# Cached keys and values loaded in pairs of tiles: two slots of two tiles in place of four slots of one

## The chip, the cores and the metric

One core of a Trainium2 chip runs the whole program. The metric is the device time of one launch in microseconds.

## The reference, cut to what matters

One inference step of a two-layer trunk (model width 1024): differential attention and an MLP, then a shared key and value projection, forgetting attention and an MLP. It runs on a prompt of 1024 rows and on 8 decode streams of 16 new rows each, with 1024 cached rows per stream. The change touches only the attention of the decode streams, once per layer:

```python
# differential attention, one stream: k, v are the 1024 cached rows and the 16 new ones
s = einsum('qhmd,khmd->hmqk', q, k) * 64 ** -0.5     # 8 heads x 2 maps
p = softmax(s)
o = einsum('hqk,khe->qhe', p[:, 0] - lam * p[:, 1], v)
# forgetting attention: 16 heads, s + (c_q - c_k) with cumulative log-forget sums before the softmax
```

## The kernel before

The phases follow one another: dense projections, prompt attention, decode attention ("da"), output projection, MLP, and the same again for the second layer, whose decode attention is "db". `decode_attention` (called twice, with `fox` for the second layer) handles the 8 streams (NB) one after another. The cached rows of a stream are 8 tiles (CT) of 128 rows by 1024 columns, float32, 512 KB each, for keys and as many for values. SBUF holds four key tiles (`k_tiles`, KR = 4) and four value tiles (`v_tiles`, VR = 4).

TensorE (`stream`) works on the keys of stream b beside the values of stream b-1, in nine steps t = 0 to 8. `keys(b, t)` transposes key tile t (8 matmuls into two PSUM banks; ScalarE and VectorE copy them to `kT`, L1521 and L1460), `scores(b, t)` multiplies it with the queries, `probs` transposes the probabilities, and `values(b, v)` multiplies value tile v (16 matmuls, L1402). A step runs keys of t+1, scores of t, and then the values and probabilities that two lists name; value tile 8 is the stream's new rows:

```python
VALUES = [[], [], [], [0], [1, 2], [3, 4], [5, 6], [7, 8], []]
PROBS = [[], [], [0], [1], [2], [3], [4], [], []]
```

`select` then brings the heads of stream b-1 into rows, and the next stream begins. The first stream has keys alone and the last values alone; seven have both.

SyncE's queue (SP) issues all loads of cached tiles, in one fixed order; a wait in it holds back what stands behind. `load_k(b, t)` (L1268) waits on `s_ktr`, which counts two per transposed key tile and starts at 2 KR = 8, so tile t goes out when tile t-4 has been transposed. `load_v(b, t)` (L1273) waits on `s_pv`, which counts one per multiplied value tile, with the same distance of four tiles; the first tiles of a stream follow the last ones of the stream before. In the loop, key tile t is followed by value tile t-2 of the stream before. TensorE waits for a tile on one semaphore per slot (`s_kd`, `s_vd`), which a load raises by 16 when all of it has landed.

Of the kernel before, what the change touches and what calls it, by code (L numbers as in the profile page):

```python
# [19 lines left out]
NB, NQ = 8, 16  # L20
PAST = 1024
CT = PAST // P
# [98 lines left out]
def scope(core, ctx, tag):  # L121
    nc = core.nc

    def sb(name, shape, dt=F32):
        return ctx.enter_context(nc.sbuf_tensor(f"{tag}_{name}", shape, dt))

    def ps(name, shape):
        return ctx.enter_context(nc.psum_tensor(f"{tag}_{name}", shape, F32))

    def sem(name):  # L130

        s = nc.alloc_semaphore(name=f"{tag}_{name}")
        core.sems.append(s)
        return s

    return sb, ps, sem
# [1080 lines left out]
def decode_attention(nc, core, tag, fox, q_rows, k_new, v_new, k_cache, v_cache, logf_new, logf_cache, cum, o_rows):  # L1217
# [4 lines left out]
    with ExitStack() as ctx:  # L1222
        sb, ps, sem = scope(core, ctx, tag)
        KR = VR = 4
        kr, vr = sb("k_tiles", [P, KR, D]), sb("v_tiles", [P, VR, D])
# [15 lines left out]
        s_new, s_nt, s_ne, s_qb, s_ktr, s_qk, s_sm, s_mx, s_nm, s_e, s_cf, s_ptr, s_pv, s_oe, s_sel, s_st = (  # L1241
            sem(x) for x in ("new", "nt", "ne", "qb", "ktr", "qk", "sm", "mx", "nm", "exp", "cf", "ptr", "pv", "oe",
                             "sel", "st"))
        s_kd, s_vd = [sem(f"kd{x}") for x in range(KR)], [sem(f"vd{x}") for x in range(VR)]
        s_ke, s_se, s_pe = ([sem(f"{n}{x}") for x in range(2)] for n in ("ke", "se", "pe"))
        if fox:
            lf = sb("logf", [P, CT, P])
# [15 lines left out]

        @block.sync
        def _(sp):
            def load_k(b, t):
                sp.wait_ge(s_ktr, b * 16 + 2 * t + 2)
                sp.dma_start(kr[:, t % KR, :], k_cache[bass.ds(b * CT + t, 1)].rearrange("a p n -> (a p) n"))\  # L1268
                    .then_inc(s_kd[t % KR], 16)

            def load_v(b, t):
                sp.wait_ge(s_pv, b * (CT + 1) + (t + 2 if t >= VR else t + 1))
                sp.dma_start(vr[:, t % VR, :], v_cache[bass.ds(b * CT + t, 1)].rearrange("a p n -> (a p) n"))\  # L1273
                    .then_inc(s_vd[t % VR], 16)

            sp.dma_start(nr[:, 0, :], q_rows).then_inc(s_new, 16)
            sp.dma_start(nr[:, 1, :], k_new).then_inc(s_new, 16)
            if fox:
                sp.dma_start(lfn[:], logf_new).then_inc(s_lf, 16)
                for x in range(2):  # L1280
                    sp.dma_start(hs[16 * x:16 * x + 16].rearrange("a g p -> a (g p)"),
                                 core.hsel).then_inc(s_lf, 16)
                for b in range(NB):
                    sp.dma_start(lf[:, :, b * 16:(b + 1) * 16],
                                 logf_cache[b].rearrange("(t p) h -> p t h", p=P)).then_inc(s_lf, 16)
                for t in range(KR):
                    load_k(0, t)
                sp.wait_ge(s_cv, 11)
                sp.dma_start(cum.rearrange("a p k -> p a k"), ch[:].bitcast(F32)).then_inc(s_cd, 16)
                sp.wait_ge(s_cd, 16)  # L1290
                for x in range(2):
                    sp.dma_start(cb[16 * x:16 * x + 16].bitcast(F32),
                                 cum[x].rearrange("(b h) k -> h b k", h=16)).then_inc(s_cd, 16)

            for t in range(KR if fox else 0, CT):
                load_k(0, t)
            with sp.Fori(1, NB) as b:
                for t in range(CT + 2):
                    if t < CT:
                        load_k(b, t)  # L1300
                    if t >= 2:
                        load_v(b - 1, t - 2)
            for t in range(CT):
                load_v(NB - 1, t)
            sp.wait_ge(s_st, 16 * NB + 16)

        @block.gpsimd
# [11 lines left out]
        def _(pe):  # L1319
# [23 lines left out]
            pe.wait_ge(s_ne, 4)  # L1343

            def keys(b, t):
                pe.wait_ge(s_kd[t % KR], b * 32 + 16 * (t // KR + 1))
                for g in range(2):
                    pe.wait_ge(s_ke[g], b * CT + t + 1)
                    for c_ in range(4):
                        ins = pe.transpose(KB[g][:, c_, :], kr[:, t % KR, (4 * g + c_) * P:(4 * g + c_ + 1) * P],  # L1350
                                           core.ident)
                    ins.then_inc(s_ktr, 1)
# [36 lines left out]
            def values(b, t):  # L1389
                pair = t // 2  # L1390
                if t == 0:
                    pe.wait_ge(s_oe, b + 1)
                    pe.wait_ge(s_st, 16)
                if t % 2 == 0:
                    pe.wait_ge(s_pe[pair % 2], b * PU[pair % 2] + pair // 2 + 2)
                if t < CT:
                    pe.wait_ge(s_vd[t % VR], b * 32 + 16 * (t // VR + 1))
                for g in range(2):
                    for j in range(4):
                        cols = slice((4 * g + j) * P, (4 * g + j + 1) * P)  # L1400
                        v = vr[:, t % VR, cols] if t < CT else vn[:, cols]
                        ins = pe.matmul(OB[g][32 * j:32 * j + 32, :], pT[:, t, g, 32 * j:32 * j + 32], v,  # L1402
                                        start=t == 0, stop=t == CT)
                ins.then_inc(s_pv, 1)
# [20 lines left out]
            def stream(bs, bv):  # L1425
                if bs is not None:
                    keys(bs, 0)
                for t in range(CT + 1):
                    if bs is not None:
                        if t + 1 < CT:  # L1430
                            keys(bs, t + 1)
                        scores(bs, t)
                    if bv is not None:
                        for v in VALUES[t]:
                            values(bv, v)
                        for pair in PROBS[t]:
                            probs(bv, pair)
                if bv is not None:
                    select(bv)
# [178 lines left out]
def stream_step(nc, a, o):  # L1618
# [20 lines left out]
    with ExitStack() as ctx:  # L1639
# [4 lines left out]
        with ExitStack() as rows:  # L1644
# [4 lines left out]
                        + [(wa, 2 * D + c, "store", (kv["av_p"], kv["av_s"], c)) for c in (0, HALF)])  # L1649
        prompt_attention(nc, core, "pa", False, q, kv["ak_p"], kv["av_p"], None, None, ao)  # L1650
        decode_attention(nc, core, "da", False, q[SEQ:ROWS, :], kv["ak_s"], kv["av_s"], cak, cav, None, None, None, ao)
        with ExitStack() as rows:
            core.normed_rows(rows, "b")
# [10 lines left out]
                        forget=(w[:, 2 * D:2 * D + 16], a["b_f"], fp, fs), following=a["norm_attn"][1, :], swap=3)  # L1664
        prompt_attention(nc, core, "pb", True, q, kv["bk_p"], kv["bv_p"], fp, cum_parts, ao)
        decode_attention(nc, core, "db", True, q[SEQ:ROWS, :], kv["bk_s"], kv["bv_s"], cbk, cbv, fs,
                         a["cache_b_logf"], cum, ao)
        with ExitStack() as rows:
# [37 lines left out]
```

## Time and profile before

| | us |
|---|---|
| median of 3 runs | 3873.42 (3869.03 to 3877.24) |
| span of the profiled execution, first to last instruction | 3875.0 |
| TensorE busy in it | 3483.5 |
| decode attention of layer 1, about | 647 to 876 |
| decode attention of layer 2, about | 2600 to 2897 |

No time apart from the span is listed for the profiled execution; the span lies inside the spread of the runs. Times in the rows are microseconds from the start of the span, unless marked ns. L1402 is line 1402 of the kernel before. SPq is SyncE's queue, PE is TensorE and PEld its weight loads, DVE is VectorE and ACT is ScalarE.

### The profile page before, as it was taken

How to read it: one execution, taken by the hardware profiler on the slowest of the kernel's cores; microseconds unless marked ns; L12 is line 12 of the kernel's file. 1: busy time of each engine (PE TensorE's matmuls, PEld its weight loads, DVE VectorE, ACT ScalarE, POOL GpSimd, SP SyncE). 2: the span in 40 equal slices, each digit the busy share in tenths (PEclk: the TensorE clock that was granted, in tenths of full speed). 3: DMA queues.
4: the chain of work that ended last, by engine and by line, in shares of the span. 5: the costliest groups of instructions: out<-in, count | busy, mean ns of one | idle time of the engine just before them, and what ended most of it. 6: DMA issues, size and time to landing. Idle time of an engine off the chain costs nothing. (4 is left out here: it accounts for less than half of the span.)

```text
span 3875.0 us, 59511 instructions
## 1 busy us (share of the span) xinstructions
PE 3483.5 (90%) x22994; PEld 2992.9 (77%) x22994; DVE 1676.6 (43%) x2828; ACT 1099.1 (28%) x2118; POOL 478.8 (12%) x188
## 2 busy tenths in 40 slices
PE   6998887886799999999799978877978799999998
PEld 5886776765699999999588767765656799999997
DVE  4432886545444444444212156643432344444445
ACT  3001664433211111222202046642332221121112
POOL 2110000002011111111211000000001111111110
PEclk9998998998899999999799989988998899999999
DMA  4223443972111111110212143427762111111111
GB/s 141 90 81 85 93 92 112 337 289 89 60 38 38 43 43 43 43 43 11 72 61 90 52 95 77 84 61 231 276 229 71 49 43 43 43 43 43 43 43 49
DMA packets 284887, 345.93 MB, mean 89 GB/s; under 512 B 155136, under 2 KB 204448, under 8 KB 284768
## 3 DMA queue, kind: packets, MB, share of 16 engines
q1 hardware_dynamic: 262352, 296.18, 24.7%
q10 hardware_dynamic: 20128, 39.93, 2.9%
q0 software_dynamic: 2304, 8.39, 0.7%
q8 instruction: 72, 1.18, 0.1%
q14 instruction: 31, 0.25, 0.0%
HBM read 300.46 MB, written 43.98 MB: 89 GB/s over the span
## 5 line engine op out<-in xcount | busy, mean ns | idle before, releaser
L772 DVE TENSOR_TENSOR h_rows<-h_rows,m_dn 128x512 f32<-128x512 f32 x576 | 391.4, 686 | 325.4 <-PE m_dn L346 325.4
L344 PE MATMUL m_dn<-m_dn_hi,m_hid_hi 128*128 128x512 f32 x1152 | 449.4, 390 | 0.0
L345 PE MATMUL m_dn<-m_dn_lo,m_hid_hi 128*128 128x512 f32 x1152 | 448.4, 389 | 0.0
L346 PE MATMUL m_dn<-m_dn_hi,m_hid_lo 128*128 128x512 f32 x1152 | 448.2, 389 | 0.0
L756 DVE TENSOR_TENSOR m_relu<-m_relu 128x384 f32<-128x384 f32 x192 | 157.3, 819 | 515.2 <-ACT m_relu L737 515.2
L344 PE MATMUL m_up<-b_xt_hi,m_up_hi 128*128 128x384 f32 x768 | 261.7, 341 | 17.1 <-POOL m_up_lo L677 17.1
L344 PE MATMUL m_up<-c_xt_hi,m_up_hi 128*128 128x384 f32 x768 | 262.0, 341 | 15.1 <-POOL m_up_lo L677 15.1
L677 POOL TENSOR_TENSOR m_up_lo<-m_up_raw,m_up_hi 128x2048 fp32r<-128x2048 f32 x32 | 147.6, 4614 | 931.4 <-ACT m_up_hi L727 931.4
L346 PE MATMUL m_up<-c_xt_hi,m_up_lo 128*128 128x384 f32 x768 | 259.6, 338 | 0.0
L345 PE MATMUL m_up<-c_xt_lo,m_up_hi 128*128 128x384 f32 x768 | 259.6, 338 | 0.0
L345 PE MATMUL m_up<-b_xt_lo,m_up_hi 128*128 128x384 f32 x768 | 259.4, 338 | 0.0
L346 PE MATMUL m_up<-b_xt_hi,m_up_lo 128*128 128x384 f32 x768 | 259.3, 338 | 0.0
L346 PEld LDWEIGHTS m_dn<-m_dn_hi,m_hid_lo 128*128 128x128 f32 x1152 | 216.3, 188 | 45.4
L344 PEld LDWEIGHTS m_dn<-m_dn_hi,m_hid_hi 128*128 128x128 f32 x1152 | 216.3, 188 | 44.7 <-DVE h_rows L772 1.2
L345 PEld LDWEIGHTS m_dn<-m_dn_lo,m_hid_hi 128*128 128x128 f32 x1152 | 216.3, 188 | 43.4
L732 ACT ACTIVATE m_dn_hi<-m_dn_raw 128x2048 fp32r<-128x2048 f32 x32 | 61.3, 1916 | 632.8 <-PE m_dn L346 631.5
L737 ACT ACTIVATE m_relu<-m_up 128x384 f32<-128x384 f32 x192 | 94.5, 492 | 446.9 <-PE m_up L346 446.9
L679 POOL TENSOR_TENSOR m_dn_lo<-m_dn_raw,m_dn_hi 128x2048 fp32r<-128x2048 f32 x32 | 147.6, 4612 | 550.3 <-ACT m_dn_hi L732 550.3
L344 PE MATMUL kv_acc<-kv_w_hi,b_xt_hi 128*128 128x512 f32 x432 | 177.3, 410 | 6.4 <-POOL kv_w_lo L451 6.4
L345 PE MATMUL kv_acc<-kv_w_lo,b_xt_hi 128*128 128x512 f32 x432 | 175.7, 407 | 0.0
L346 PE MATMUL kv_acc<-kv_w_hi,b_xt_lo 128*128 128x512 f32 x432 | 175.5, 406 | 0.0
L344 PE MATMUL qkv_acc<-qkv_w_hi,a_xt_hi 128*128 128x512 f32 x432 | 171.8, 398 | 0.0
(328 smaller groups left out, 6943.2 us busy)
## 6 DMA issues: line engine op xcount, KB each, us to landing
da_k_tiles<-in_cache_a_k SPq DMA_DIRECT2D x64, 512.0 KB, 5.8
da_v_tiles<-in_cache_a_v SPq DMA_DIRECT2D x64, 512.0 KB, 5.2
m_up_raw<-in_w_up SPq DMA_DIRECT2D x32, 1024.0 KB, 5.3
m_dn_raw<-in_w_down SPq DMA_DIRECT2D x32, 1024.0 KB, 4.8
db_k_tiles<-in_cache_b_k SPq DMA_DIRECT2D x64, 512.0 KB, 4.9
db_v_tiles<-in_cache_b_v SPq DMA_DIRECT2D x64, 512.0 KB, 4.9
qkv_w_raw<-in_w_qkv_a SPq DMA_DIRECT2D x24, 512.0 KB, 4.0
pa_k_dup<-out_ak_p SPq DMA_DIRECT2D x32, 256.0 KB, 4.4
```

What stands on the lines that cost most here:

```text
L344: pe.matmul(out, lh, rh, start=start, stop=False)
L345: pe.matmul(out, lh, rl, start=False, stop=False)
L346: return pe.matmul(out, ll, rh, start=False, stop=stop)
L677: pool.tensor_tensor(up_lo[:], up_raw[:], up_hi[:].bitcast(F32), ALU.subtract).then_inc(s_ul, 1)
L679: pool.tensor_tensor(dn_lo[:], dn_raw[:], dn_hi[:].bitcast(F32), ALU.subtract).then_inc(s_dl, 1)
L732: act.activation(dn_hi[:], dn_raw[:], ACT.Copy).then_inc(s_dh, 1)
L737: act.activation(rl[:, n % 2, :], ups[n % 3][:, 0:GW], ACT.Relu).then_inc(s_ue, 1)
L756: dve.tensor_tensor(sq[:, n % 2, :], rl[:, n % 2, :], rl[:, n % 2, :], ALU.mult).then_inc(s_sq, 1)
L772: dve.tensor_tensor(hc, hc, dns[n % 3][:], ALU.add).then_inc(s_de, 1)
```

## The change

Keys and values are loaded two tiles at a time. A slot is now half of the same buffer (two tiles), there are two slots and two semaphores each for keys and for values, and SP's order alternates by pairs: key pair p, then value pair p-1 of the stream before. The wait ahead of a load is that of its second tile, t = 2 pair + 1. TensorE's waits name the pair's semaphore. The count that each wait asks for stays, and the arithmetic too.

```diff
@@ -1241,7 +1241,7 @@
         s_new, s_nt, s_ne, s_qb, s_ktr, s_qk, s_sm, s_mx, s_nm, s_e, s_cf, s_ptr, s_pv, s_oe, s_sel, s_st = (
             sem(x) for x in ("new", "nt", "ne", "qb", "ktr", "qk", "sm", "mx", "nm", "exp", "cf", "ptr", "pv", "oe",
                              "sel", "st"))
-        s_kd, s_vd = [sem(f"kd{x}") for x in range(KR)], [sem(f"vd{x}") for x in range(VR)]
+        s_kd, s_vd = [sem(f"kd{x}") for x in range(2)], [sem(f"vd{x}") for x in range(2)]
         s_ke, s_se, s_pe = ([sem(f"{n}{x}") for x in range(2)] for n in ("ke", "se", "pe"))
         if fox:
             lf = sb("logf", [P, CT, P])
@@ -1263,15 +1263,17 @@
 
         @block.sync
         def _(sp):
-            def load_k(b, t):
+            def load_k(b, pair):
+                t, x = 2 * pair + 1, pair % 2
                 sp.wait_ge(s_ktr, b * 16 + 2 * t + 2)
-                sp.dma_start(kr[:, t % KR, :], k_cache[bass.ds(b * CT + t, 1)].rearrange("a p n -> (a p) n"))\
-                    .then_inc(s_kd[t % KR], 16)
-
-            def load_v(b, t):
+                sp.dma_start(kr[:, 2 * x:2 * x + 2, :], k_cache[bass.ds(b * CT + 2 * pair, 2)].rearrange(
+                    "a p n -> p a n")).then_inc(s_kd[x], 16)
+
+            def load_v(b, pair):
+                t, x = 2 * pair + 1, pair % 2
                 sp.wait_ge(s_pv, b * (CT + 1) + (t + 2 if t >= VR else t + 1))
-                sp.dma_start(vr[:, t % VR, :], v_cache[bass.ds(b * CT + t, 1)].rearrange("a p n -> (a p) n"))\
-                    .then_inc(s_vd[t % VR], 16)
+                sp.dma_start(vr[:, 2 * x:2 * x + 2, :], v_cache[bass.ds(b * CT + 2 * pair, 2)].rearrange(
+                    "a p n -> p a n")).then_inc(s_vd[x], 16)
 
             sp.dma_start(nr[:, 0, :], q_rows).then_inc(s_new, 16)
             sp.dma_start(nr[:, 1, :], k_new).then_inc(s_new, 16)
@@ -1283,8 +1285,8 @@
                 for b in range(NB):
                     sp.dma_start(lf[:, :, b * 16:(b + 1) * 16],
                                  logf_cache[b].rearrange("(t p) h -> p t h", p=P)).then_inc(s_lf, 16)
-                for t in range(KR):
-                    load_k(0, t)
+                for pair in range(KR // 2):
+                    load_k(0, pair)
                 sp.wait_ge(s_cv, 11)
                 sp.dma_start(cum.rearrange("a p k -> p a k"), ch[:].bitcast(F32)).then_inc(s_cd, 16)
                 sp.wait_ge(s_cd, 16)
@@ -1292,16 +1294,16 @@
                     sp.dma_start(cb[16 * x:16 * x + 16].bitcast(F32),
                                  cum[x].rearrange("(b h) k -> h b k", h=16)).then_inc(s_cd, 16)
 
-            for t in range(KR if fox else 0, CT):
-                load_k(0, t)
+            for pair in range(KR // 2 if fox else 0, CT // 2):
+                load_k(0, pair)
             with sp.Fori(1, NB) as b:
-                for t in range(CT + 2):
-                    if t < CT:
-                        load_k(b, t)
-                    if t >= 2:
-                        load_v(b - 1, t - 2)
-            for t in range(CT):
-                load_v(NB - 1, t)
+                for pair in range(CT // 2 + 1):
+                    if pair < CT // 2:
+                        load_k(b, pair)
+                    if pair >= 1:
+                        load_v(b - 1, pair - 1)
+            for pair in range(CT // 2):
+                load_v(NB - 1, pair)
             sp.wait_ge(s_st, 16 * NB + 16)
 
         @block.gpsimd
@@ -1343,7 +1345,7 @@
             pe.wait_ge(s_ne, 4)
 
             def keys(b, t):
-                pe.wait_ge(s_kd[t % KR], b * 32 + 16 * (t // KR + 1))
+                pe.wait_ge(s_kd[t // 2 % 2], b * 32 + 16 * (t // KR + 1))
                 for g in range(2):
                     pe.wait_ge(s_ke[g], b * CT + t + 1)
                     for c_ in range(4):
@@ -1394,7 +1396,7 @@
                 if t % 2 == 0:
                     pe.wait_ge(s_pe[pair % 2], b * PU[pair % 2] + pair // 2 + 2)
                 if t < CT:
-                    pe.wait_ge(s_vd[t % VR], b * 32 + 16 * (t // VR + 1))
+                    pe.wait_ge(s_vd[t // 2 % 2], b * 32 + 16 * (t // VR + 1))
                 for g in range(2):
                     for j in range(4):
                         cols = slice((4 * g + j) * P, (4 * g + j + 1) * P)
```

## Rows read from the trace of the kernel before

**Rows 1.** The page's first line.
```profile
span 3875.0 us, 59511 instructions
```

**Rows 2.** Busy time of the engines in stretches of the first decode attention.
```profile
core 0: us, PE busy (x) PEld busy (x) DVE busy (x) ACT busy (x) POOL busy (x), PEclk, DMA share, GB/s
729.00:752.50 23.50, 22.13 (x388) 17.88 (x388) 12.28 (x23) 10.09 (x22) 0.58 (x2) 1.00 0.91 334
...
752.00:752.50 0.50, 0.50 (x6) 0.50 (x6) 0.00 (x0) 0.41 (x1) 0.00 (x0) 1.00 1.00 410
```

**Rows 3.** DMA issues of the page; then landing times of da_k_tiles.
```profile
da_k_tiles<-in_cache_a_k SPq DMA_DIRECT2D x64, 512.0 KB, 5.8
...
m_up_raw<-in_w_up SPq DMA_DIRECT2D x32, 1024.0 KB, 5.3
m_dn_raw<-in_w_down SPq DMA_DIRECT2D x32, 1024.0 KB, 4.8
...
DMA to landing us min/median/max: 3.4/5.8/9.9
```

**Rows 4.** Timeline of SP's queue in one stream of the first attention.
```profile
730.45 0.33 SPq L1268 DMA_DIRECT2D da_k_tiles<-in_cache_a_k  x1
...
737.00 0.33 SPq L1273 DMA_DIRECT2D da_v_tiles<-in_cache_a_v  x1
...
739.47 3.24 SPq L1273 DMA_DIRECT2D da_v_tiles<-in_cache_a_v  x3
```

**Rows 5.** Timeline of TensorE in that stream: start, us, then the group.
```profile
729.18 1.09 PE L1350 MATMUL da_kb<-const_sb,da_k_tiles 128*128 128x128 f32 x8 [1.26 <-ACT da_kT L1521]
...
732.62 1.09 PE L1350 MATMUL da_kb<-const_sb,da_k_tiles 128*128 128x128 f32 x8
...
734.71 1.08 PE L1350 MATMUL da_kb<-const_sb,da_k_tiles 128*128 128x128 f32 x8
...
738.64 1.06 PE L1402 MATMUL da_ob<-da_v_tiles,da_probs_T 128*32 128x128 f32 x32
...
740.13 1.04 PE L1350 MATMUL da_kb<-const_sb,da_k_tiles 128*128 128x128 f32 x8
...
741.55 1.06 PE L1402 MATMUL da_ob<-da_v_tiles,da_probs_T 128*32 128x128 f32 x32
...
744.46 1.37 PE L1402 MATMUL da_ob<-da_v_tiles,da_probs_T 128*32 128x128 f32 x32
```

**Rows 6.** Timeline of one stream of the second attention.
```profile
2754.50 0.33 SPq L1268 DMA_DIRECT2D db_k_tiles<-in_cache_b_k  x1
...
2760.44 1.04 PE L1350 MATMUL db_kb<-const_sb,db_k_tiles 128*128 128x128 f32 x8
...
2766.72 4.02 SPq L1273 DMA_DIRECT2D db_v_tiles<-in_cache_b_v  x3
...
2769.56 1.08 PE L1402 MATMUL db_ob<-db_v_tiles,db_probs_T 128*32 128x128 f32 x32
```

**Rows 7.** What TensorE's value products waited for: us, times.
```profile
DMA da_v_tiles<-in_cache_a_v: 6.2, 11
...
DMA db_v_tiles<-in_cache_b_v: 3.8, 5
```

**Rows 8.** Timeline of the first attention's first and last streams.
```profile
658.22 3.87 PE L1350 MATMUL da_kb<-const_sb,da_k_tiles 128*128 128x128 f32 x16 [0.69 <-ACT da_new_T L1543]
...
665.81 1.23 PE L1350 MATMUL da_kb<-const_sb,da_k_tiles 128*128 128x128 f32 x8
...
857.71 1.09 PE L1386 MATMUL da_pb<-const_sb,da_probs 128*128 128x128 f32 x4 [4.18 <-ACT da_probs L1536]
...
861.84 1.87 PE L1402 MATMUL da_ob<-da_v_tiles,da_probs_T 128*32 128x128 f32 x32
...
865.08 0.64 PE L1402 MATMUL da_ob<-da_v_tiles,da_probs_T 128*32 128x128 f32 x16 [0.21 <-DVE da_probs_T L1484]
...
867.42 0.64 PE L1402 MATMUL da_ob<-da_v_tiles,da_probs_T 128*32 128x128 f32 x16 [1.11 <-DMA da_v_tiles<-in_cache_a_v]
```

## Prediction

> **What bounds the kernel now.** The profiled execution spans 3875.0 us [rows 1]; the median of the three runs is 3873.4, so the sum below is made against 3875.0 and carried over to the median, 1.6 us lower and inside the spread of the runs (3869 to 3877). A change of 0.2%, 7.7 us, is about what a measurement of this kernel can tell from none.
>
> I read the busy shares of the two decode attentions first. In a stretch of the first one, TensorE is busy 22.13 of 23.5 us while the DMA engines are busy 91% of the time, moving 334 GB/s [rows 2]. The reader is to see two resources near their limit at once, in one dependence loop: TensorE sets the pace, and each load is issued only when TensorE has let go of a slot. Whether the change costs anything is therefore a question of lead: the time from the release of a slot to the first use of what is loaded into it, against the time that the load takes to land. I then read the landing times [rows 3], then one stream of the first attention, the queue's issues and TensorE's uses in order of time [rows 4, 5], the same two places of the second attention [rows 6], what waits for loads already [rows 7], and the first and last streams, where the pipeline fills and drains [rows 8].
>
> **What the change does to the leads.** Bytes, matmuls and copies stay. 256 issues of 512 KB become 128 of 1024 KB. SP's issue time of 0.33 us each is hidden behind its waits (SP waits for TensorE before most loads), so halving it is worth nothing. What moves is each release. Tile t could be loaded when tile t-4 was used; now tiles 2p and 2p+1 wait until tile 2p-3 is used. The even tile loses one tile's use of lead, and it must wait for the whole megabyte, since both halves count on one semaphore.
>
> **How long a pair takes to land.** No row shows such a pair. From below: the two MLP loads of the same 1024 KB, on the same queue, land in 4.8 and 5.3 us; a single tile needs at least 3.4 us, and one more 512 KB at the 410 GB/s of a slice with full engines is 1.3 us, which makes 4.7 [rows 2, 3]. From above: single key tiles in the first attention land in 5.8 us, queued behind others [rows 3]. I take 5.0, since the decisive pairs are issued when the queue has run empty, and keep 4.8 and 5.8 for the range. A pair queued directly behind another lands 2.7 us after it (1.05 MB at about 390 GB/s, between 364, which is 334 over 0.91, and 410).
>
> The Trainium skill (DMA: Bandwidth & Descriptors, Anatomy of one DMA) fits a transfer as 2.0 us plus bytes over 436 GB/s, for DMAs issued from GpSimd. That is 3.2 us for a tile and 4.4 for a pair; the rows have 3.4 at least and 4.8, a little more. With 4.4 the sum below would come to about 19 us in place of 37, an estimate from that page.
>
> **First attention, a full stream** (keys of stream b beside values of b-1; seven of them). Four places, each as landing less lead:
> - Values 4 and 5. They are released when value tile 1 is used. Tiles 1 and 2 are multiplied from 738.64 to 739.70, so tile 1 is done near 739.2, and SP issues what that releases at 739.47. Tiles 3 and 4 run from 741.55, tile 4 from 742.1. The lead is 2.6 us; 5.0 - 2.6 = 2.4 us of wait. Now tile 4 is issued at about 737.0, after tile 0. [rows 4, 5]
> - Keys 4 and 5. Released by key tile 1 (729.18 + 1.09), issued at 730.45, needed at 734.71: lead 4.26, wait 0.75. Now tile 4 goes out after tile 0. [rows 4, 5]
> - Keys 6 and 7. Issued after key tile 3, at 733.8. They are the third megabyte since 730.45 (keys 4 and 5, values 2 and 3 behind them in SP's order), so they land at 730.45 + 5.0 + 2 x 2.7 = 740.85; needed at 740.13, plus the 0.75 just lost. Nothing, or 0.35 at 364 GB/s; I take 0.2.
> - Values 6 and 7. Issued when tile 3 is done, 742.1 plus a shift of 1 and 0.3 for the issue: 743.4; they land at 748.4. They are needed near 745.2 + 3.35 = 748.6, because tile 4 was late: nothing.
>
> The other pairs (keys 0 to 3, values 0 to 3) have leads over 7 us. They go out at the end of the stream, and the select stage and the late softmax lie between; with a period longer by 3 us the engines have more time for the same bytes. Everything behind a stalled matmul on TensorE's queue waits with it: the next keys, their evacuations on ScalarE and VectorE, and so the scores. TensorE has no idle time between there and the end of the stream that could take this back [rows 2, 5]. Sum: 2.4 + 0.75 + 0.2 = 3.35 us, times 7 = 23.5.
>
> Credit: TensorE and its weight loads now wait 6.2 us in 11 places for value tiles. The second attention has 3.8 us of these, in its last stream as its timeline shows, and the last stream of the first has the same pattern, so some 2.5 us lie in the full streams [rows 7]. I let these go: -2.5.
>
> First stream (keys alone): key tile 1 ends at 662.1, key tile 4 starts at 665.81, lead 3.6: +1.4. Last stream (values alone): tile 1 is done near 862.8, so the pair lands near 868.0. Tile 4 ran at 865.08, but tile 5 waited until 867.42 for its own load; with tile 4 at 868.0 everything behind is about 1.8 us later [rows 8]. Attention one: 23.5 - 2.5 + 1.4 + 1.8 = 24.2.
>
> **Second attention.** Each tile has two more matmuls there, for the key bias, so the leads are longer. Keys: issued at 2754.50, needed at 2760.44, lead 5.9, no wait. Values 4 and 5: issued at 2766.72, needed at 2769.56 + 0.54 = 2770.1, lead 3.4, wait 1.6, seven times 11.2 [rows 6]. The first stream's key lead is as long, so nothing; the last adds 1.8 as in the first attention. Sum 13.0.
>
> Together 24.2 + 13.0 = 37.2 us: 3910.6 from the median, 1.0% slower. The phases before and after are untouched: each attention starts when the one before is done, and the next waits for its last store, so the loss can't hide there.
>
> With a landing of 4.8: first attention 7 x (2.2 + 0.55) - 2.5 + 1.2 + 1.6 = 19.6, second 7 x 1.4 + 1.6 = 11.4, together 31: 3904. With 5.8: 7 x (3.2 + 1.55 + 0.4) - 2.5 + 2.2 + 2.6 = 38.4 and 7 x 2.4 + 2.6 = 19.4, together 58: 3931.
>
> **Rivals.**
> 1. *The clock falls too.* After an idle time of 4.18 us TensorE ran slow until about 863.7: 32 value matmuls took 1.87 us in place of 1.06 [rows 8, 5]. Some 5.2 us of work fell into that time, and 5.2 x (1 - 1.06 / 1.87) is about 2.2 us lost. Idle times of 1.3 us in the streams leave the granted clock at 1.00 [rows 2, 5]. The new stall of 2.4 us lies between. If each of the 14 brings a fall, 14 x 2.2 = 31 more: 3941. Against it: the stall is nearer to 1.3 than to 4.2, amid dense work. Chance 0.10.
> 2. *Landing under load.* The pairs land in 5.8 us or more, as single tiles do now: 3931 and up. For it: the engines are 91% busy. Against: the queue has just drained when values 4 and 5 go out. Chance 0.10.
> 3. *No loss, or a gain.* Larger transfers keep the engines less busy per byte. Were a pair to land within the lead of 2.6 us, the new waits would be nothing and the 10.0 us of present waits for value tiles would go [rows 7]: 3863. It decides where landing falls under 2.6 us in the first attention and 3.4 in the second; half the bytes already take 3.4 at best [rows 3]. Chance 0.02 faster, and 0.04 for a loss under 7.7 us, where slack that I don't see absorbs most. The Trainium skill (DMA: Bandwidth & Descriptors, Rules for kernel authors) advises 128 partitions and 1 MiB or more per DMA for the most bandwidth; it speaks for this rival, and no row shows that these loads are short of bandwidth rather than of lead.
>
> The forecast itself has the rest, 0.74.
>
> **How the numbers follow.** Likeliest time 3910. The range takes in the landing bounds, 3904 and 3931, and below them a part of the loss being absorbed: 3894 to 3935. Outside lie rivals 1 and 3. Faster 0.02, same 0.04, slower 0.94.
>
> **What the profile after would show.** 32 issues of 1024 KB for each of the four tiles, landing in 4.8 to 5.8 us; TensorE's wait for value loads near 7 x 2.4 plus the last stream in the first attention and 7 x 1.6 in the second, at value tile 4; a smaller wait at key tile 4 in the first alone; streams longer by about 3 us in the first attention and 1.6 in the second; a lower DMA share; the same granted clock. Wrong if the waits stand at other tiles, if the landing lies outside 4.8 to 5.8, or if matmuls behind the stall are longer.

## The result, and the profile after

The changed kernel takes 3932.3 us (median of 4 runs, 3927.3 to 3935.7) against 3875.3 for the kernel before on the same chips: a ratio of 1.014, 95% interval 1.011 to 1.017, so 43 to 66 us more.

The page of the changed kernel and its DMA issues, which answer to [rows 1, 3]:

```profile
span 3929.6 us, 59047 instructions
...
da_k_tiles<-in_cache_a_k SPq DMA_DIRECT2D x32, 1024.0 KB, 6.4
da_v_tiles<-in_cache_a_v SPq DMA_DIRECT2D x32, 1024.0 KB, 5.6
...
db_v_tiles<-in_cache_b_v SPq DMA_DIRECT2D x32, 1024.0 KB, 5.7
```

The span grew by 54.6 us. The two attentions took 53.9 of it (from their first load of new rows to the next phase's first load: 230.2 to 257.9, and 297.9 to 324.1). What waits for loads now, which answers to [rows 7]; the first row stands under the key tiles of the first attention, the others under the value products:

```profile
DMA da_k_tiles<-in_cache_a_k: 8.2, 11
...
DMA da_v_tiles<-in_cache_a_v: 38.8, 16
...
DMA db_v_tiles<-in_cache_b_v: 26.9, 16
```

(The sums count TensorE and its weight loads both, so a wait can stand in them twice. Below I take the waits one at a time from TensorE's timeline.) One full stream of the first attention, SP and TensorE together, against [rows 4, 5]:

```profile
765.26 0.37 SPq L1269 DMA_DIRECT2D da_k_tiles<-in_cache_a_k  x1
...
770.21 1.09 PE L1352 MATMUL da_kb<-const_sb,da_k_tiles 128*128 128x128 f32 x8 [0.52 <-DMA da_k_tiles<-in_cache_a_k]
...
774.16 1.06 PE L1404 MATMUL da_ob<-da_v_tiles,da_probs_T 128*32 128x128 f32 x32
774.99 3.28 SPq L1275 DMA_DIRECT2D da_v_tiles<-in_cache_a_v  x2
...
777.07 0.62 PE L1404 MATMUL da_ob<-da_v_tiles,da_probs_T 128*32 128x128 f32 x16
...
779.92 0.64 PE L1404 MATMUL da_ob<-da_v_tiles,da_probs_T 128*32 128x128 f32 x16 [2.23 <-DMA da_v_tiles<-in_cache_a_v]
```

The reader is to see value tile 1 done, the pair of tiles 4 and 5 issued at 774.99, tile 3 multiplied, and then TensorE idle for 2.23 us until 779.92, 4.9 us after the issue. Key tile 4 waits 0.52 us, again 4.9 us after its issue. The same place in the second attention, against [rows 6], and its last stream:

```profile
2801.09 4.06 SPq L1275 DMA_DIRECT2D db_v_tiles<-in_cache_b_v  x2
...
2805.88 0.64 PE L1404 MATMUL db_ob<-db_v_tiles,db_probs_T 128*32 128x128 f32 x16 [1.31 <-DMA db_v_tiles<-in_cache_b_v]
...
2807.26 1.92 PE L1352 MATMUL db_kb<-const_sb,db_k_tiles 128*128 128x128 f32 x8
...
2937.53 1.08 PE L1404 MATMUL db_ob<-db_v_tiles,db_probs_T 128*32 128x128 f32 x16 [3.87 <-DMA db_v_tiles<-in_cache_b_v]
```

The wait is 1.31 us, but the next eight transposes behind it take 1.92 us in place of 1.04, and the products after the last stream's wait 1.08 in place of 0.64. Busy times by stretch show why (the columns are those of [rows 2]); the stretches are 4 us from the stalls of the second attention, and of a stream of the first that has no such loss and one that has:

```profile
2806.00:2810.00 4.00, 4.00 (x37) 3.07 (x34) 0.69 (x1) 1.19 (x2) 0.00 (x0) 0.57 0.90 356
...
780.00:784.00 4.00, 4.00 (x82) 3.10 (x86) 0.69 (x1) 1.09 (x2) 0.00 (x0) 1.00 1.02 418
750.00:754.00 4.00, 3.59 (x48) 3.00 (x52) 0.69 (x1) 1.20 (x2) 0.00 (x0) 0.72 1.02 411
```

The granted clock fell from its upper to its lower level (2.4 to 1.2 GHz) right after the stall, for 3.4 us. This happened in six of the seven full streams of the second attention and in three of the first. What one fall costs follows from the distance of two streams, here between the last reductions of the scores (two neighbours of the kernel after, then of the kernel before):

```profile
2783.28 0.16 DVE L1600 TENSOR_REDUCE db_neg_max<-db_max 128x2 f32<-128x10 f32 x1
2817.19 0.16 DVE L1600 TENSOR_REDUCE db_neg_max<-db_max 128x2 f32<-128x10 f32 x1
```

```profile
2779.75 0.16 DVE L1598 TENSOR_REDUCE db_neg_max<-db_max 128x2 f32<-128x10 f32 x1
2810.57 0.16 DVE L1598 TENSOR_REDUCE db_neg_max<-db_max 128x2 f32<-128x10 f32 x1
```

33.91 us against 30.82, so 3.09 more, of which 1.31 is the wait and 1.8 the fall. The other five streams with a fall give 1.8 as well, and the one without a fall is longer by its waits and 0.4 us.

### The profile page after: what moved, and what is told of

It is laid out like the page before. It is cut to its first block and busy times, and to the rows that moved or that the text cites. A ratio compares the mean times of both kernels' runs of the same rounds, so it can differ in the third digit from the quotient of the medians.

```text
span 3929.6 us, 59047 instructions
## 1 busy us (share of the span) xinstructions
PE 3504.6 (89%) x22994; PEld 3007.2 (77%) x22994; DVE 1678.4 (43%) x2828; ACT 1101.4 (28%) x2118; POOL 478.6 (12%) x188
```

## Experiments

In each, "over" or "under" is against the kernel before, which ran beside it. The us over or under are differences of medians unless said; the ratio is estimated apart from them and can give one to three microseconds more or less. Waits and falls of the clock are counted in one profiled execution of each kernel. The first four ran on one chip, the next three on a second, the last three on a third. A ratio stands with its 95% interval.

**Keys or values alone.** The loads of one of the two go back to single tiles, with their four semaphores and their place in SP's order:

```diff
-            def load_v(b, pair):
-                t, x = 2 * pair + 1, pair % 2
+            def load_v(b, t):
                 sp.wait_ge(s_pv, b * (CT + 1) + (t + 2 if t >= VR else t + 1))
-                sp.dma_start(vr[:, 2 * x:2 * x + 2, :], v_cache[bass.ds(b * CT + 2 * pair, 2)]...
+                sp.dma_start(vr[:, t % VR, :], v_cache[bass.ds(b * CT + t, 1)]...
```

> Keys in pairs, values one tile at a time with four slots and four semaphores. If the loss is lead less landing at two places, only the wait at key tile 4 of the first attention is left: 7 x 0.65 us, 1.4 in its first stream, and the granted clock stays at 1.00 in the second attention: 4 to 10 us over the kernel before (3877 to 3885). Rival: larger loads cost by their size wherever they are, so keys carry about half of the loss: 3900 or more.

3887.2 us against 3876.6, ratio 1.0023 (1.0014 to 1.0033): 11 us by the medians, 9 by the ratio. Key tile 4 of the first attention waits 0.46 to 0.66 us per stream. The streams of the second attention are 30.8 us apart as before, and its clock stays at 1.00 in them. That is as the lead has it, at the upper end of my range or just above; not foreseen are waits of 0.4 to 1.5 us for single value tiles in three streams of the first attention, 4.1 us in all against 2.2 in the kernel before.

> Values in pairs, keys one tile at a time. If values 4 and 5 carry the loss, its wait of about 2.3 us in the first attention and 1.5 in the second is here in full, with the falls of the granted clock behind it, and the last streams lose some 4 us each: 45 to 52 us over the kernel before (3920 to 3927). Rival (the loss is shared evenly by keys and values): about 3900.

3914.0, ratio 1.0092 (1.0079 to 1.0105): 37 us, less than I said. The waits at value tile 4 are there, 2.07 to 4.19 us and 1.21 to 1.59, but the clock fell in only four of the 14 full streams. So values cost three to four times what keys do, and how often the clock falls is not fixed by the length of the wait. The two together make 48 us of the 57; the changed kernel has five falls more, which at 1.8 us each is about the rest.

**Later release, without larger loads.** SP waits as in the changed kernel, and then issues two loads of 512 KB, each tile with its own semaphore:

```diff
             def load_v(b, pair):
+                last = 2 * pair + 1
+                sp.wait_ge(s_pv, b * (CT + 1) + (last + 2 if last >= VR else last + 1))
+                for t in (2 * pair, 2 * pair + 1):
+                    sp.dma_start(vr[:, t % VR, :], v_cache[bass.ds(b * CT + t, 1)]...)\
+                        .then_inc(s_vd[t % VR], 16)
```

> SP's order and waits are those of the changed kernel, but each pair is two loads of 512 KB with a semaphore for each tile. This splits the loss in two: the later release and the wait for the whole megabyte. If both count, value tile 4 lands about 3.6 us after its issue in place of 4.9, so its wait falls to 1.0 us in the first attention and 0.2 in the second, too short for a fall of the clock there: 8 to 18 us over the kernel before (3882 to 3892). Rival (the release alone makes the loss, the size of a load does nothing): 3925 to 3935 as the changed kernel. Rival (size alone makes it): as the kernel before, 3875.

3892.9, ratio 1.0042 (1.0029 to 1.0055): 16 us. The waits in the first attention are 0.46 to 1.67 us at tile 4, with 0.3 to 1.9 at tile 6 in five streams; the second has 0.37 and 0.64 in two streams and a fall of the clock in one. So the later release alone costs some 16 us, and the other 41 come only when TensorE also waits for the whole megabyte, the falls of the clock among them (nine in the full streams, against one here).

**The release earlier, by TensorE's order.** The changed kernel, with value products in whole pairs:

```diff
-        VALUES = [[], [], [], [0], [1, 2], [3, 4], [5, 6], [7, 8], []]
+        VALUES = [[], [], [], [0, 1], [2, 3], [4, 5], [6, 7], [8], []]
```

> The changed kernel with TensorE's value products in whole pairs: tiles 0 and 1 in step 3, 2 and 3 in step 4, 4 and 5 in step 5, 6 and 7 in step 6, the new rows in step 7. The release of values 4 and 5 is then two steps (over 5 us) ahead of their use. By lead less landing the value waits go and the clock stays up; the wait at key tile 4 of the first attention stays: 0 to 10 us over the kernel before (3873 to 3885). Rival (the engines lack bandwidth for pairs, so the wait shows up at another tile): 3900 or more.

3885.7, ratio 1.0029 (1.0018 to 1.0040): 9 us by the medians, 11 by the ratio. In the second attention no value wait is left in the full streams, they are 30.8 us apart, and the clock stays up. In the first attention the value waits are not gone, as I had expected, but small: 0.2 to 1.2 us a stream at the pair 4 and 5, beside 0.4 to 1.2 for keys; the clock stays up there too. One line thus gives back some four fifths of the loss, with every load still a megabyte. The same line in two other kernels missed:

> The kernel before (single tiles, four slots) with the value products in whole pairs, as in pairs_value_steps_even. Value tiles 6 and 7 are then used a little sooner after they are issued, 4 and 5 no later than now. If TensorE's work sets the pace and the loads have lead enough, it stays where the kernel before is: -4 to +5 us. Rival (the even steps are themselves a gain, which hid part of the loss of the pairs): 10 us or more below the kernel before.

3898.3, ratio 1.0051 (1.0035 to 1.0067): 21 us. I had overlooked that tile 5 is used one step sooner by this list, while single loads issue it only after value tile 4 and key tile 7; it waits 1.1 to 1.6 us in each stream of the first attention. In the second attention the full streams are as before, but the clock was at its lower level through the last stream: the two last streams are 4.7 and 6.8 us longer than before, more than half of the loss in this trace.

> Values in pairs with even value steps, keys one tile at a time. It takes the last wait, that of key tile 4, out of pairs_value_steps_even (7.5 us there): 0 to 6 us over the kernel before. Rival (the remaining 9 us there come from the engines being short of bandwidth in the first attention, not from the lead of the keys): 7 to 12 us over it.

3905.6, ratio 1.0070 (1.0057 to 1.0083): 28 us, far from both expectations. Values 4 and 5 wait 1.6 to 2.9 us in the first attention and land after 7.1 us in the median. The timeline shows them landing 7.4 us after an issue at 712.00, where the same pair in pairs_value_steps_even took 6.0. In one microsecond of that time the engines were 97% busy and moved only 172 GB/s. What slows them there is open.

**Work in place of the stall.** Eight transposes that nobody reads, between value tiles 3 and 4 of the changed kernel:

```diff
+                if t == 4:
+                    for n in range(8):
+                        pe.transpose(PB[0][:, n % 2, n // 4, :], pr[:, n // 4, (n % 4) * P:(n % 4 + 1) * P], core.ident)
                 if t < CT:
                     pe.wait_ge(s_vd[t // 2 % 2], b * 32 + 16 * (t // VR + 1))
```

> The changed kernel with eight extra 128x128 transposes (1.09 us of work whose result nobody reads) between value tiles 3 and 4, where TensorE stands idle for values 4 and 5. In the full streams they only take the place of idle time, 2.3 to 1.2 us in the first attention and 1.5 to 0.4 in the second, so the loads' part of the loss stays as it is. If the falls of the granted clock (7 of 7 full streams of the second attention, 2 of 7 of the first, about 1.8 us each) come from that idle time, most go: 3914 to 3922. Rival (the clock falls for another reason, such as the activity in the streams as a whole): 3930 to 3936, with the same falls.

3911.6, ratio 1.0088 (1.0074 to 1.0101), against 1.0140 (1.0110 to 1.0171) without the work: 128 matmuls more, and some 20 us less, a little below my range. (The changed kernel's falls, which I had counted as seven and two, are six and three.) TensorE's timeline in the second attention, and the stretch around it:

```profile
2826.98 1.09 PE L1400 MATMUL db_pb<-const_sb,db_probs 128*128 128x128 f32 x8
2828.53 0.64 PE L1407 MATMUL db_ob<-db_v_tiles,db_probs_T 128*32 128x128 f32 x16 [0.46 <-DMA db_v_tiles<-in_cache_b_v]
...
2829.60 1.04 PE L1352 MATMUL db_kb<-const_sb,db_k_tiles 128*128 128x128 f32 x8
```

```profile
2826.00:2832.00 6.00, 5.54 (x87) 3.98 (x83) 1.45 (x3) 1.74 (x4) 0.00 (x0) 1.00 0.93 335
```

The load lands no sooner, the wait is shorter by the work, and the transposes of the next key tile take 1.04 us again. Of nine falls in the full streams one is left: 8 x 1.8 = 14 us; the two last streams, whose waits shrank too, give 4.4. Together that is about the gain. And the one that is left does not follow the stall. It stands behind another idle time, which every kernel here has between two streams, where TensorE waits 0.99 us for ScalarE ahead of `select`; the 32 products of that stage took 1.96 us in the kernel before and 3.58 here:

```profile
2706.46 3.58 PE L1421 MATMUL db_pb<-db_o_diag,const_sb 128*16 128x64 f32 x32 [0.99 <-ACT db_o_diag L1533]
```

The single falls in the second attention of pair_release_single_loads, values_pairs_steps_even and value_pairs_four_slots stand in the same place. They cost 1.1 to 1.6 us, and no load is awaited there, so the clock can fall in these streams without a late load too, though seldom.

**More slots.** Value pairs get four slots in place of two, in both attentions (in the second, the zeros of the scan move into the buffer of the probabilities to make room). TensorE's order and the size of the loads stay:

```diff
-        KR = VR = 4
+        KR, VR = 4, 8
...
-                t, x = 2 * pair + 1, pair % 2
-                sp.wait_ge(s_pv, b * (CT + 1) + (t + 2 if t >= VR else t + 1))
+                t, x = 2 * pair + 1, pair
+                sp.wait_ge(s_pv, b * (CT + 1) + t + 1)
```

> The changed kernel with four slots for value pairs (eight tiles) in both attentions; TensorE's order, the size of the loads and the keys stay. Values 4 and 5 no longer wait for a slot of their own stream. If lead less landing makes the loss, TensorE's waits for values and the falls of the clock go, the last streams too find their values loaded, and the wait at key tile 4 of the first attention stays (some 7 us): -4 to +8 us of the kernel before. Rival (loads of a megabyte are slower in themselves, whatever the lead): 3895 or more.

3876.7, ratio 0.9998 (0.9986 to 1.0010). The first attention's waits for values, and how long their loads took to land:

```profile
DMA da_v_tiles<-in_cache_a_v: 1.8, 7
...
DMA to landing us min/median/max: 6.7/7.9/12.0
```

The loads land later than in the changed kernel (median 5.6 there), and yet TensorE waits at most 0.45 us for a value tile in a stream of the first attention, and for none in the second; the waits for key tiles stay, 0.5 to 0.6 us in six of the full streams and 1.7 in the first. That is the plainest evidence that lead made the loss. The next two give the first attention four slots for key pairs as well, and the kernel before the same room, eight slots of one tile:

> As value_pairs_four_slots, and in the first attention four slots for key pairs as well (there is no room for that in the second). The wait at key tile 4 goes too. The kernel before has 10 us of waits for values, so by the lead this is 0 to 10 us below it. Rival (the engines at 91% are the limit of the first attention, so that more slots only move the wait): 0 to 8 us above it.

3867.7, ratio 0.9972 (0.9961 to 0.9983): 8 us under the kernel before by the medians, 11 by the ratio, and the best with pairs. No key or value wait is left in its trace; the full streams of the first attention are 24.75 us apart. The rival, that the engines are the limit there, falls.

> The kernel before (loads of single tiles) with eight slots for values in both attentions and for keys in the first: the same room as pairs_four_slots_keys_too. If only the lead counts, both come out within 0.2% of each other, 0 to 10 us below the kernel before. Rival (larger loads are a gain once they have the lead, through fewer issues or busier engines): the pairs are 8 us or more faster than this.

3866.3, ratio 0.9976 (0.9965 to 0.9988). With the lead there, pairs and single tiles cost the same: the size of the load is worth nothing either way here.

## Why the prediction was right, and where it was mis-sized

I forecast 3910 and 37 us lost; 57 came by the medians, 54.6 by the two spans. The sign, the places and the mechanism of lead against landing held; some 17 us of size were missing. That 3932 lies inside the range of 3894 to 3935 is in part luck: the upper part of the range stood for pairs that land in 5.8 us (3931), and they landed in 5.0; the time got there by falls of the clock, which I had put outside the range. Two of my signs of being wrong came up, longer matmuls behind the stall and, in the key loads of the first attention, a median landing of 6.4 us; the second brought no wait, since the pairs that land so late have lead to spare.

- **Landing, 5.0 us.** Right: values 4 and 5 took 4.7 to 5.3 in the full streams. That a pair can be priced by another load of the same size on the same queue [rows 3] held.
- **Value tile 4.** Forecast 2.4 and 1.6 us per stream; TensorE waits 2.23 to 2.44 and 1.31 to 1.89, in all 16.1 and 10.4 us against 16.8 and 11.2.
- **Key tile 4, first attention only.** Forecast 0.75; 0.52 to 0.68, and 0.93 in the first full stream. Key tiles 6 and 7 never waited in a full stream, as the bound near zero had it.
- **The credit of 2.5 us.** The small value waits of the full streams are gone in the first attention; by TensorE's timeline alone they were 2.2. The 3.8 us of [rows 7] are not part of its 6.2, as my sentence has it, but the second attention's own; I took them as the like of the last stream's.
- **The granted clock.** This step failed. I put it down as a rival with a chance of 0.10, since the stall lay nearer to one of 1.3 us that leaves the clock alone than to one of 4.2 us that doesn't. Nine of 14 stalls brought it down, at 1.8 us each (I had 2.2): 16 us. Length doesn't order them: 1.3 us did it in the second attention, and 2.3 us mostly didn't in the first. fill_the_stall shows that the idle time is the cause: with 1.1 us of it filled, no fall follows the stall. Why the same idle time does it in one place and not in another is open.
- **The last streams.** Forecast 1.8 us each; they grew by 4.1 and 4.3. In the first attention my working held up to tile 5: counted from the last reduction of the scores, tile 4 begins 3.0 us later than before (it waits 3.6 us; my working has 2.9) and tile 5 1.8. What I left out stands behind it: the pair 6 and 7, which landed 6.5 us after its issue, makes tile 6 2.4 us late, and from tile 5 on TensorE runs at the lower clock. In the second the pair 4 and 5 took 6.1 us to land, not 5.0, and the products behind it run at the lower clock.

Three slips in my working change little. 334 over 0.91 is 367 GB/s, not 364. The 19 us that I gave for a landing of 4.4 come to 21 by the sum's own terms. And the present waits of 10.0 us in rival 3 count TensorE and its weight loads both; TensorE alone has 6.0.

With the terms as measured: first attention 16.1 + 4.7 + 3 x 1.8 - 2.5 = 23.7 in its full streams (23.2 by the timeline), second 10.4 + 0.3 + 6 x 1.8 = 21.5 (21.8), last streams 8.4; the first streams add 0.5 where I had 1.4. That is the loss.

The Trainium skill (DMA: Bandwidth & Descriptors, Anatomy of one DMA) has a fit for DMAs issued from GpSimd by which a load of 1024 KB takes 4.4 us, an estimate for these, which SP issues; the rows have 4.7 to 4.8 at least. By that estimate the waits for values would have come out at 1.8 and 1.0. The rule of the Trainium skill to make DMAs of 1 MiB or more (DMA: Bandwidth & Descriptors, Rules for kernel authors) is for the most bandwidth; here singles_eight_slots and pairs_four_slots_keys_too are within 0.1% of each other, so no run shows a gain from it.

## What to carry to other kernels

Before merging loads, write down for each slot when it is released and when its next content is used; compare that lead with the landing of the merged load, whole, since the first tile now waits for the last byte. With the same SBUF, two slots of two have less lead than four of one, and only the places count where the lead is shorter than the landing (here values 4 and 5, and in the first attention keys 4 and 5); reordering the consumer's steps gave most of it back, and more slots gave all of it. (The same reordering made the kernel with single loads slower: where the lead is tight is a matter of both orders, the consumer's and the queue's.) A stall on TensorE in dense work must be priced with the clock that may fall after it: here that was nearly a third of the loss.

## What the runs showed of the hardware

Idle times of 1.3 to 1.9 us on TensorE were followed by 3.4 us at the lower clock in six of the seven full streams of one phase, at 1.8 us each, while idle times of 2.2 to 2.4 us in a similar phase did it in three of seven. Eight useless transposes in the gap made the kernel some 20 us faster. An idle time of 1.0 us with no load awaited was followed by a fall in single streams of four other kernels.

A load of 1024 KB that SP issued with little ahead of it landed in 4.7 to 5.3 us, one of 512 KB in 3.3 to 3.4 at best; with more loads under way the medians of the 1024 KB loads were 5.4 to 6.4 us in the changed kernel, and 7.9 for the values of the first attention where they had four slots.
